# mLSTM scan of a hybrid diffusion step: gates in one row per direction, head and chunk, and weights made inside the scan

## What was changed

The three blocks become one. Gates are laid out so that every direction, head and chunk has a row of its own among 128 partitions and 128 columns; sums and maxima are taken inside a chunk, and the maxima are carried from chunk to chunk by one scan over a single row. Key products are multiplied by a 0/1 mask for either direction as they leave PSUM. The rows of weights' exponents are stored to memory once and, for each scan step, read back spread over all 128 partitions; ScalarE takes the exponential with the column as bias, and VectorE makes the weights of the next step inside the scan. The state update becomes four multiply-adds, and so does the sum of both directions. The projection weights `wo` lie at another place in SBUF, and some semaphores are cleared and freed on GpSimd.

```diff
-        gi, gf = ar.take([NT, 64]), ar.take([NT, 64])
+        gi, gf = ar.take([P]), ar.take([P])
+        def chunk_row(t, way):
+            return 64 * way + (SEG - 1 if t == CTX_TILE else 1 + t if way == 0 else NT - 1 - t)
...
             def _(sp):
+                sp.wait_ge(r1_rdy, 1)
+                sp.dma_start(r1_rows, r1).then_inc(r1_stored, 16)
+                sp.wait_ge(r1_stored, 16)
+                for i, (t, way) in enumerate(order):
+                    if i >= RB:
+                        sp.wait_ge(sw_rdy, i - RB + 1)
+                    sp.dma_start(rb[i % RB], bass.AP(r1_rows.tensor, chunk_row(t, way) * P, [[0, P], [SEG * P, MH], [1, P]])).then_inc(rb_in[i % RB], 16)
+                    if i == RB - 1:
...
+                        sp.dma_start(wo[0], wo_src[:, :, 0:BANK]).then_inc(wo_in[0], 16)
...
             def _(pe):
+                for n in range(2):
+                    products(n)
+                    turn_k(n)
+                pe.wait_ge(ends_rdy, 1)
+                for n in range(2):
+                    last = nc.tensor.transpose(bank(2)[0:1, n * P:(n + 1) * P], ends[:, n:n + 1], ident)
+                last.then_inc(ends_turned, 1)
...
+                pe.wait_ge(kq_cp, 2 * NT)
+                pe.wait_ge(cols_rdy, 1)
                 pe.wait_ge(c_in, 64)
                 for i, (t, way) in enumerate(order):
                     pe.wait_ge(kw_rdy, i + 1)
...
+                    pe.wait_ge(sw_rdy, i + 1)
+                    for h in range(MH):
+                        last = nc.tensor.matmul(bank(b)[:, h * MA:(h + 1) * MA], sw[i % 2][:, h, :], vb[:, t, h, :], start=True, stop=True)
                     last.then_inc(sc_mm, 1)
...
             def _(act):
+                def exps(i):
+                    t, way = order[i]
+                    act.wait_ge(rb_in[i % RB], 16 * (i // RB + 1))
+                    for h in range(MH):
+                        r = chunk_row(t, way) + SEG * h
+                        ins = nc.scalar.activation(rb[i % RB][:, h, :], rb[i % RB][:, h, :], ACT.Exp, bias=cols[:, 0, r:r + 1])
+                    ins.then_inc(ew_exp, 1)
...
                 for i, (t, way) in enumerate(order):
                     if t != CTX_TILE:
                         act.wait_ge(sc_mm, i + 1)
                         act.wait_ge(sc_used, i - 1)
...
+                    if i + 2 < len(order):
+                        exps(i + 2)
                     for u in range(NT):
                         if whole_after(u) == i:
                             squares_of(u)
...
             def _(dve):
+                def masked_products(n):
+                    dve.wait_ge(kq_mm, n + 1)
+                    for way in range(2):
+                        v.tensor_tensor(kqm[:, way, KQ[n], :].rearrange("p (h t) -> p h t", h=MH), bank(4 + n % 2).rearrange("p (h t) -> p h t", h=MH),
+                                        bc(scanmask[:, way:way + 1, :], (P, MH, P)), ALU.mult).then_inc(kq_cp, 1)
...
+                st.add(v.tensor_tensor_scan(bT[FW], ones_row[FW], gfT[FW], 0.0, ALU.mult, ALU.add))
...
+                masked_products(1)
+                dve.wait_ge(ends_turned, 1)
+                st.link(v.tensor_copy(f_row[0:1], bank(2)[0:1, 0:P]))
+                v.tensor_tensor_scan(m_row[0:1, 1:P + 1], f_row[0:1], bank(2)[0:1, P:2 * P], 0.0, ALU.add, ALU.max).then_inc(m_row_rdy, 1)
+                masked_products(2)
...
+                def weights(i):
+                    t, way = order[i]
+                    dve.wait_ge(ew_exp, i + 1)
+                    if i >= 2:
+                        dve.wait_ge(sc_mm, i - 1)
+                    else:
+                        dve.wait_ge(kq_cp, 2 * NT)
+                    v.scalar_tensor_tensor(out=sw[i % 2], in0=rb[i % RB], scalar=BIG, in1=kqm[:, way, t, :].rearrange("p (h t) -> p h t", h=MH),
+                                           op0=ALU.min, op1=ALU.mult).then_inc(sw_rdy, 1)
+                weights(0)
...
                 for i, (t, way) in enumerate(order):
+                    if i + 1 < len(order):
+                        weights(i + 1)
...
-                        st.link(nc.vector.tensor_tensor(ct[0:MD], cs[0:MD, hs, :], bc(decay[0:MD, hs, t:t + 1], (MD, MH, MA)), ALU.mult))
-                        st.add(nc.vector.tensor_tensor(cs[0:MD, hs, :], ct[0:MD], p4(b + 2, MD), ALU.add))
+                        for h in range(MH):
+                            r = chunk_row(t, way) + SEG * h
+                            c = cs[0:MD, MH * way + h, :]
+                            st.add(v.scalar_tensor_tensor(out=c, in0=c, scalar=decay[0:MD, r:r + 1], in1=bank(b + 2)[0:MD, h * MA:(h + 1) * MA], op0=ALU.mult, op1=ALU.add))
...
-                        nc.vector.tensor_tensor(dst, dst, num[:, :, 0:MD], ALU.add).then_inc(sc_used, 1)
+                        dve.wait_ge(sc_used, i)
+                        for h in range(MH):
+                            ins = v.scalar_tensor_tensor(out=dst[:, h], in0=num[:, h, 0:MD], scalar=dn[:, h:h + 1], in1=dst[:, h], op0=ALU.mult, op1=ALU.add)
+                        ins.then_inc(sc_used, 1)
```

More of the change, by code:

```diff
@@ L57 @@
 N_GATES = 16
+SEG = NT + 2
+BIG = 3e38
 C_QA, C_KA, C_VA = 0, AW, 2 * AW
@@ L145, in first_sem, with second_sem @@
             return first_sems[-1]
+        def second_sem(name):
+            second_sems.append(nc.alloc_semaphore(name))
+            return second_sems[-1]
         def bank(n, cols=BANK, at=0):
@@ L472, in program @@
         assert tab1_at + 2 * TAB_SLOTS * GRID_W <= end_free - TAB_SLOTS * GRID_W >= ar.at
-        att_in, tab_in = sem("att_in"), [sem(f"tab_in{n}") for n in range(4)]
-        pool_in, rpb_spread = sem("pool_in"), sem("rpb_spread")
+        att_in, tab_in = second_sem("att_in"), [second_sem(f"tab_in{n}") for n in range(4)]
+        pool_in, rpb_spread = second_sem("pool_in"), second_sem("rpb_spread")
         def load_table(sp, h):
@@ L941, in program @@
         ar.at = after_mlstm_in
[L942 to L954, removed]
@@ L1074, in program @@
-        ar.at = keep
-        keep_s = ar.at
-        cs = ar.take([8, MA])
-        c_in = sem("state_in")
-        scanmask = ar.take([2, P])
-        am = [ar.take([NT, P]) for _ in range(2)]
-        ew = [ar.take([NT, P]) for _ in range(2)]
-        sm_in, am_rdy, bc_mm, ew_add, ew_exp, sw_rdy = (sem(n) for n in (
-            "scanmask_in", "a_masked", "weights_mm", "weights_added", "weights_exp", "sw_ready"))
-        row_order = [MH * way + h for h in range(MH) for way in (1, 0)]
-        def a_col(t, way, h0=0, n=1):
-            return cols[:, t, 0, 32 * way + h0:32 * way + h0 + n]
@@ L1143, in program @@
-        ar.at = keep_s
-        ar.at += 8 * MA
-        cctx = ar.take([8, MA])
+        cols, decay = ar.take([4, P]), ar.take([P])
+        giT, gfT, bT, top, mT, r1, w1, w2 = (ar.take([P]) for _ in range(8))
+        ones_row, zero_row, diag, f_row = (ar.take([P]) for _ in range(4))
+        scanmask = ar.take([2, P])
+        k_rows, m0, ends, r1e, min_, ewe = ar.take([2]), ar.take([1]), ar.take([2]), ar.take([1]), ar.take([1]), ar.take([1])
+        m_row = ar.take([P + 1])
+        RB = 4
@@ L1148, in program @@
+        rb = [ar.take([MH, P]) for _ in range(RB)]
+        sw = [ar.take([MH, P]) for _ in range(2)]
+        cs, cctx = ar.take([8, MA]), ar.take([8, MA])
         hn = [ar.take([MH, MA]) for _ in range(2)]
-        ct = ar.take([MH, MA])
         dn = ar.take([MH])
@@ L1153, in program @@
         sq = ar.take([MD])
[L1155 to L1156 removed]
+        ssb, tb = (ar.take([NT * MH]) for _ in range(2))
+        ar_top = Arena(sb, ar.columns)
+        ar_top.at = ar.columns - 8 * TOK - NT * MW
+        kqm = ar_top.take([2, NT, MH * P])
+        knat = ar_top.take([NT, MW])
+        wo_at = SB_COLUMNS - 3 * KD * DF - 2 * KD * BANK
+        assert ar.at <= wo_at and wo_at + KD * BANK <= ar.columns - 8 * TOK - NT * MW
         wo = [sb[:, wo_at + n * KD * BANK:wo_at + (n + 1) * KD * BANK].rearrange("p (k n) -> p k n", k=KD) for n in range(2)]
         wo_src = w_out.rearrange("(k p) n -> p k n", p=P)
+        r1_rows = nc.dram_tensor("r1_rows", [P, P], F32, kind="Internal").ap()
         wo_in = [sem("wo_in0"), sem("wo_in1")]
[L1160 to L1163 removed]
+        g_in, m0_in, c_in = sem("gate_in"), sem("state_m_in"), sem("state_in")
+        m0_zeroed, g_turned, g_copied, f_abs, f_exp = (sem(n) for n in ("m0_zeroed", "gate_turned", "gate_copied", "f_abs", "f_softplus"))
+        ends_rdy, ends_turned, m_row_rdy, m_in_mm, r1_rdy, r1_stored, e_rdy, ewe_rdy = (sem(n) for n in (
+            "ends_ready", "ends_turned", "m_row_ready", "m_in_mm", "r1_ready", "r1_stored", "exps_ready", "ewe_ready"))
+        ew_turned, dec_mm, cols_rdy = sem("cols_turned"), sem("decay_mm"), sem("cols_ready")
+        kq_mm, kq_cp, kn_turned, kn_cp = sem("kq_mm"), sem("kq_masked"), sem("k_turned"), sem("k_copied")
+        rb_in = [sem(f"r1_spread{n}") for n in range(RB)]
```

(148 more changed lines are left out.)

232 lines of the change are left out of this document (40 added, 192 removed).

## What the kernel has to compute

```python
def step(carry, xs):                      # one chunk, all heads
    C, n, m = carry
    qt, kt, vt, li, lf = xs
    b = jnp.cumsum(lf, axis=-1)           # lf = log_sigmoid(f_pre), li = i_pre
    dmat = jnp.where(causal, b[..., :, None] - b[..., None, :] + li[..., None, :], -jnp.inf)
    inter = b + m[..., None]
    m_t = jnp.maximum(inter, jnp.max(dmat, axis=-1))
    w_intra = jnp.exp(dmat - m_t[..., None])
    w_inter = jnp.exp(inter - m_t)
    s = jnp.einsum('bhtd,bhsd->bhts', qt, kt) * w_intra
    num = w_inter[..., None] * jnp.einsum('bhtd,bhde->bhte', qt, C) + jnp.einsum('bhts,bhse->bhte', s, vt)
    den = w_inter * jnp.einsum('bhtd,bhd->bht', qt, n) + jnp.sum(s, axis=-1)
    h = num / jnp.maximum(jnp.abs(den), jnp.exp(-m_t))[..., None]
    b_end = b[..., -1]
    g = b_end[..., None] - b + li
    m_new = jnp.maximum(b_end + m, jnp.max(g, axis=-1))
    decay = jnp.exp(b_end + m - m_new)
    kw = kt * jnp.exp(g - m_new[..., None])[..., None]
    C_new = decay[..., None, None] * C + jnp.einsum('bhsd,bhse->bhde', kw, vt)
    n_new = decay[..., None] * n + jnp.sum(kw, axis=2)
    return (C_new, n_new, m_new), h
...
h_b, (Cb, nb, mb) = mlstm_chunkwise(flip(q), flip(k), flip(v), ...)
h = h_f + flip(h_b)
hb = hb * lax.rsqrt(jnp.mean(hb * hb, axis=-1, keepdims=True) + EPS) * ml_norm
```

## Where the time went without the edit

| | |
|---|---|
| time, median of three runs | 1532.44 us |
| profiled execution, its time and its span | 1534.17 us, 1532.5 us |
| mean granted TensorE clock | 0.940 |
| TensorE matmul busy | 1360.5 us (89%) |
| VectorE busy | 533.3 us (35%) |
| ScalarE busy | 297.2 us (19%) |
| GpSimd busy | 177.7 us (12%) |

### Profiler output for the unedited kernel

The page is one execution under the profiler, slowest core; times in us unless marked ns, Lnnn a source line. Parts: engine busy times, 40 slices in busy tenths (PEclk is TensorE's granted clock), DMA queues, the critical chain, the costliest instruction groups (busy, mean ns, idle before and its releaser), DMA issues. The chain is left out here.

```text
span 1532.5 us, 16573 instructions
## 1 busy us (share of the span) xinstructions
PE 1360.5 (89%) x6666; PEld 955.7 (62%) x6666; DVE 533.3 (35%) x1264; ACT 297.2 (19%) x645; POOL 177.7 (12%) x138
## 2 busy tenths in 40 slices
PE   3899999999999999667699994799999999999990
PEld 2445445545677778547445554778787777878860
DVE  2211461111125676589433336321212122122152
ACT  5200000222004555333311111110000000001031
POOL 0100000000011100162000000602112021110111
PEclk9999999999997999789899995799999999999995
DMA  9694420113131200010522256369668596875943
GB/s 339 229 206 157 151 96 1 41 41 76 41 47 27 42 1 23 12 63 1 180 88 83 83 219 233 84 220 301 193 234 276 191 305 191 272 246 182 313 165 111
DMA packets 122347, 220.86 MB, mean 144 GB/s; under 512 B 40902, under 2 KB 50886, under 8 KB 122120
## 3 DMA queue, kind: packets, MB, share of 16 engines
q1 hardware_dynamic: 108491, 183.87, 36.5%
q0 software_dynamic: 10528, 35.82, 8.7%
q10 hardware_dynamic: 3248, 0.08, 0.1%
HBM read 188.07 MB, written 34.75 MB: 145 GB/s over the span
## 5 line engine op out<-in xcount | busy, mean ns | idle before, releaser
L1696 PEld LDWEIGHTS ps<-sb 128*128 128x128 f32 x2048 | 334.5, 191 | 5.7 <-issue 5.7
L1696 PE MATMUL ps<-sb 128*128 128x192 f32 x2048 | 337.9, 328 | 0.0
L553 PE MATMUL ps<-sb 128*128 128x512 f32 (+1 forms) x576 | 191.6, 494 | 3.7 <-PEq L236 3.7
L556 PE MATMUL ps<-sb 128*128 128x384 f32 (+1 forms) x576 | 175.0, 464 | 0.0
L553 PEld LDWEIGHTS ps<-sb 128*128 128x128 f32 x576 | 95.7, 193 | 101.9 <-issue 99.0
L556 PEld LDWEIGHTS ps<-sb 128*128 128x128 f32 x576 | 108.7, 190 | 66.8 <-DVE sb L627 2.6
L1627 PE MATMUL ps<-sb 128*128 128x512 f32 x288 | 134.5, 623 | 0.0
L2076 DVE TENSOR_TENSOR sb<-ps,sb 128x192 f32<-128x192 f32 x64 | 22.9, 357 | 295.1 <-ACT sb L1841 295.1
L1713 PE MATMUL ps<-sb 128*128 128x512 f32 x256 | 112.4, 593 | 0.0
L1540 POOL DMA_INDIRECT moe_sum<-sb x31 | 53.9, 1737 | 423.3 <-DVE sb L2094 356.2
L1627 PEld LDWEIGHTS ps<-sb 128*128 128x128 f32 x288 | 56.8, 203 | 65.7 <-issue 65.7
(11 more groups left out here) (301 smaller groups left out, 1411.9 us busy)
## 6 DMA issues: line engine op xcount, KB each, us to landing
sb<-in_w_gate SPq DMA_DIRECT2D x16, 2048.0 KB, 8.3
sb<-in_w_up SPq DMA_DIRECT2D x16, 2048.0 KB, 13.9
sb<-in_w_down SPq DMA_DIRECT2D x32, 1024.0 KB, 10.9
sb<-in_w_ada SPq DMA_DIRECT2D x12, 2048.0 KB, 18.9
sb<-in_w_in SPq DMA_DIRECT2D x7, 1536.0 KB, 6.7
sb<-in_x_all SPq DMA_DIRECT2D x18, 512.0 KB, 7.1
h_rows<-sb POOLq DMA_DIRECT2D x12, 512.0 KB, 5.4
moe_sum<-sb SPq DMA_DIRECT2D x9, 512.0 KB, 2.7
```

The source lines that it names most:

```text
L553: last = nc.tensor.matmul(bank(i % U_BANKS)[0:m, 0:tn], w[:, k, b * m:(b + 1) * m], hT[:, k, t0:t0 + tn], start=(k == 0), stop=(k == KD - 1))
L556: last = nc.tensor.matmul(bank(i % U_BANKS)[:, 0:m], hT[:, k, t0:t0 + P], w[:, k, 0:m], start=(k == 0), stop=(k == KD - 1))
L1696: last = nc.tensor.matmul(bank(f % 2)[:, n * CAP:(n + 1) * CAP], gate_w(w_of[odd], n, k, f), xT[:, k, odd * CAP:(odd + 1) * CAP], start=(k ...
```

## Forecast, written ahead of the run

The prediction took a VectorE, ScalarE and GpSimd chain to bound the stages ahead of the scan, then VectorE, with ScalarE limiting its last eight steps; 48 - 6 + 3 = 45 to 48 us gained gave 1485 us, range 1471 to 1500.

## Measured

The kernel now needs 2.9% less time.

The changed kernel takes 1490.37 us, the median of four runs (1488.72 to 1490.98), against 1534.47 us (1531.69 to 1537.74) for the kernel before, in the runs taken together with it: a ratio of 0.971, with a 95% interval of 0.9686 to 0.9734. The profiled execution took 1490.45 us, its span is 1488.8 us, and the mean granted clock is 0.941 (0.940 before).

The account below looks back on a forecast made before the run.

Parts of the forecast that it names:

- the 45 to 48 us of the forecast: Whole kernel: net gain, written as 48 - 6 + 3 = 45 to 48 us.
- The scan starts 22 us after the gates begin: Ahead of the scan: gates and weights shrink, so the scan starts after about 22 us instead of 70.5.
- The 18 masked products: Ahead of the scan: added 128x512 products out of PSUM, 0.69 us each, 12.4 us of VectorE.
- 9 to 10 were estimated: Gate chain between the masked products: some twenty short operations, a table load and one wait, 9 to 10 us.
- 48 us forecast off the path: Ahead of the scan: start after about 22 us instead of 70.5 takes 48 us off the path.
- mostly wait: Old gate and weight stages: TensorE mostly waits through their 70.5 us.
- The first eight latent steps stay near 3.5 us: Scan, first half: VectorE gains about 0.75 us, loses about 0.9; steps stay near 3.5 us, giving back 1 us.
- ScalarE limits the last eight steps at 4.0 us, which gives back 5 us: Scan, last eight steps: exponentials, scaled numerators and squares make ScalarE the limit at some 4.0 us, giving back 5 us.
- The context steps start 3 us tighter: Start of the scan: the two context steps start about 3 us tighter, counted as gain.
- The spread loads hide: Row store and first spread load run behind the last masked products; 224 KB landed in 4.8 us, this is 256 KB.
- The danger named in the forecast: Scan: spread loads contending with projection weights pace it at 7 us a step, 1545 us; slower by over 0.5%: 0.02.
- What follows the scan is unchanged: Behind the scan: the rest of the kernel should be unchanged.

## Looking back

### Why the prediction was right, and which of its terms were off

The forecast was 1485 us, between 1471 and 1500; the kernel took 1490.37 us, 44.1 us less than before. The direction, the range and the main mechanism were right: gates and weights leave the path ahead of the scan, and the scan gives a little of it back. The gain came in under the 45 to 48 us of the forecast, whose terms add up to 45; the 1485 us stands for 47, and no term explains the difference. Several terms were off, and one statement, that ScalarE would limit the end of the scan, was not borne out.

The main cause is that the way from the attention to the scan shrank from 71.4 to 25.3 us. Two parts of it were shown by putting them back one at a time. With 1024 columns of the same kinds of operation added to the gate chain the kernel took 1505.32 us, 15.0 more, good to about 3 us: the width of the gate rows. With all weights made ahead of the scan it took 1506.95 us, 16.6 more: the weight stage vanished because its work now runs while the scan goes on anyway. Made ahead, the new weights lengthen the way to the scan by 29.2 us (26.7 with the load of the projection weights behind theirs), nearly the old weight stage's 31.2, and leave the scan 11.1 us shorter. So it is the place of the weights that pays, and the new way of making them is hardly cheaper in a stage of its own. The third part is what makes room in the scan: with the old two-operation state update and sum put back the kernel took 1494.70 us, 4.3 more. If the three add up, which no run shows, they are 35.9 of 44.1 us; the rest (masking on the way out of PSUM instead of copying there, two block boundaries less) was not taken apart by a run.

Point by point:

- **The scan starts 22 us after the gates begin.** It was 25.3 us; this is the term that was mis-sized. The 18 masked products were priced well (0.69 us forecast, 0.682 measured, 12.3 us together). Between them 13.0 us passed where 9 to 10 were estimated, and the term left out is TensorE: it waits 4.35 us for the gate chain, the granted clock is at 0.86 over that stretch and at 0.50, the 1.2 GHz level, from 612 to 624 us, and the key products of one tile take 1.9 to 2.1 us where they took 1.1 before the wait. VectorE then waits 2.3, 1.9 and 0.6 us for it. With 32 idle transposes added in TensorE's gap the stage was 2.0 us shorter, in one execution. The Trainium skill, in "TensorE: Matmul & The Clock Gate", section "What's actually happening", says that the throttled clock is the default and that activity releases it. The 0.50 behind the wait agrees; the release came late here, as the clock rose again only between 624 and 625 us, behind 12 us of matmuls. Of the 48 us forecast off the path 46.2 came. The loss is smaller than the 3.3 us of this term because the old way, too, is longer than forecast: 71.4 us to the first matmul, where the forecast counted 70.5 to GpSimd's first operation of the scan. TensorE did not "mostly wait" on that old way, as the forecast had it: its matmuls were busy for 42.6 of the 70.5 us. Nothing in the sum hung on this.
- **The first eight latent steps stay near 3.5 us.** They take 3.60, against 3.36 before. The weight operation costs 0.69 us by itself, but up to 1.33 us where GpSimd weights keys at the same time, and 0.827 in the mean; the forecast had 0.75. The Trainium skill, in "GPSIMD Engine Reference", section "Key points", says that GpSimd shares its SBUF interfaces with VectorE and contends with instructions that have two SBUF inputs; the trace agrees, since the weight operation has two, and the multiply-adds with one input in PSUM take 0.98 us for four with GpSimd beside them or not.
- **ScalarE limits the last eight steps at 4.0 us, which gives back 5 us.** This step failed. Near the end ScalarE indeed runs almost without a gap, but so does VectorE: in the step from 688.15 to 691.87 us each is busy 3.6 of 3.72 us. With the old two-operation update and sum put back, which changes VectorE's work alone, the last eight steps took 33.3 us instead of 30.0 while ScalarE was busy 23.5 us instead of 23.1. So VectorE's operations set the pace. And the base was wrong: the forecast took 3.36 us for all steps of the scan before, but in its second half they had a mean of 3.69. So only 0.5 us was given back there, and 1.9 us in the first half.
- **The context steps start 3 us tighter.** They did not: from the first matmul of the scan to the first latent state update it takes 9.15 us, against 9.05 before. This miss and the one above it cancel, by luck: the scan grew by 2.6 us where 3 were forecast.
- **The spread loads hide.** They land in 3.4 us in the median, and no exponential waits for one. The danger named in the forecast, loads that pace the scan at 7 us a step, did not come near; they show only where nothing else sets a slower pace: with all weights made in a row ahead of the scan ScalarE waited 7.8 us for them.
- **What follows the scan is unchanged.** 785.6 us against 786.3.

### What to carry to other kernels

Work that has a stage of its own because it was always made in one go may cost a fraction of it when a later, serial loop makes it piece by piece (here 11.1 us inside the scan against 29.2 ahead of it); but look first at which engine that loop keeps busy, and shorten that engine's operations to make room. Before naming the limiting engine, see whether another one has no gap either; lengthening the work of one of the two tells which sets the pace. Arrange small serial arithmetic so that its length, not its number of rows, is short: in these traces a VectorE chain pays by columns, not by rows (in the kernel before, elementwise operations on 128 and on 64 partitions of 1152 columns took 1.36 and 1.35 us). When a stage gets shorter, price it with the clock that TensorE will have after the waits that the new order makes.

### What was not expected of the hardware

- VectorE's scan over 1024 columns took 2.27 us and an elementwise operation over as many 1.22 us, so a running sum or maximum over wide rows cost nearly twice an elementwise operation.
- An operation with two SBUF inputs of 128x512 went from 0.69 to as much as 1.33 us beside GpSimd, while operations of VectorE with one input in PSUM kept their time. Which operation is hit shifts with the order of the work: in the kernel before it was the multiply of the state update, 1.18 us beside GpSimd and 0.55 without.
- Spread loads of 256 KB that landed in 3.4 us (median) in the scan landed in 4.8 us when all weights were made ahead of it, with the 2 MB load of the projection weights among them, and in 4.3 us with that load behind them.
